# A gather ring of six slots in place of seven, with one head's query weights kept in SBUF

### Which function is being tuned?

```python
def peer_block(x, w_q, q_g, sub_keys, u_tab, v_tab):
    t = x.shape[0]
    q = rms_norm((x @ w_q).reshape(t, PEER_HEADS, PEER_DKEY), q_g).reshape(t, PEER_HEADS, 2, PEER_DHALF)
    s = jnp.einsum('thcd,hcnd->thcn', q, sub_keys).astype(jnp.float32)
    s_top, i_top = lax.top_k(s, PEER_TOPK)
    ...
    best, pos = lax.top_k(cand, PEER_TOPK)
    idx = jnp.take_along_axis(cand_idx, pos, axis=-1)
    g = jax.nn.softmax(best, axis=-1)
    u = jnp.take(u_tab, idx, axis=0)
    act = jax.nn.gelu(jnp.einsum('thkd,td->thk', u, x).astype(jnp.float32), approximate=False)
    v = jnp.take(v_tab, idx, axis=0)
    return jnp.einsum('thk,thkd->td', (g * act).astype(x.dtype), v)
```

### What was edited?

The ring has six slots in place of seven, and with it the small rings `D`, `acts`, `ge` and `wge`. `UV` keeps its size: its last 8 KB per partition hold the query weights of head 7, loaded once in tile 0. The later tiles load seven heads' weights, the sample tile seven of eight.

```diff
-RING = 7
+RING = 6
...
-        UV = sb("UV", [P, RING, 2 * DM])
+        UV = sb("UV", [P, RING + 1, 2 * DM])
...
+        wq_last = cut(uvf, RING * 2 * DM, KC, 2 * NKEY)
...
                 for e in range(heads_of(t)):
                     wait(sp, "q_ps", 8 * t + e)
-                    for s in range(2):
+                    for s in range(2 if e + 4 < EH - 1 else 1):
                         sp.dma_start(wq[:, s, :, :], a["peer_w_q"][e + 4 * s]).then_inc(sem(f"wq_in{s}"), 16)
                 return
             for e in range(EH):
...
-                sp.dma_start(wq[:, e % 2, :, :], a["peer_w_q"][e]).then_inc(sem(f"wq_in{e % 2}"), 16)
+                if e < EH - 1:
+                    sp.dma_start(wq[:, e % 2, :, :], a["peer_w_q"][e]).then_inc(sem(f"wq_in{e % 2}"), 16)
+                elif t == 0:
+                    sp.dma_start(wq_last, a["peer_w_q"][e]).then_inc(sem("wq_last_in"), 16)
...
+        def head_weights(pe, t, e, slot, loads):
+
+            if e == EH - 1:
+                pe.wait_ge(sem("wq_last_in"), 16)
+                return wq_last
+            pe.wait_ge(sem(f"wq_in{slot}"), (64 - 16 * slot) * t + 16 * loads + 16)
+            return wq[:, slot, :, :]
+
...
-                    wait(pe, f"wq_in{e % 2}", 64 * t + 16 * (e // 2) + 16)
+                    w = head_weights(pe, t, e, e % 2, e // 2)
                     for k in range(4 * r, 4 * r + 4):
-                        last = pe.matmul(bank[4][:, 0:2 * NKEY], aT[:, k, :], wq[:, e % 2, k, :], start=k == 0, stop=k == KC - 1)
+                        last = pe.matmul(bank[4][:, 0:2 * NKEY], aT[:, k, :], w[:, k, :], start=k == 0, stop=k == KC - 1)
                 else:
-                    wait(pe, f"wq_in{r}", 64 * t + 16 * e + 16)
+                    w = head_weights(pe, t, e + 4 * r, r, e)
                     for k in range(KC):
-                        last = pe.matmul(bank[4][64 * r:64 * r + 64, 0:2 * NKEY], aT[:, k, 64 * r:64 * r + 64], wq[:, r, k, :],
+                        last = pe.matmul(bank[4][64 * r:64 * r + 64, 0:2 * NKEY], aT[:, k, 64 * r:64 * r + 64], w[:, k, :],
                                          start=k == 0, stop=k == KC - 1)
```

### What did one profiled run look like?

The page is one execution under the profiler, slowest core; times in us unless marked ns, Lnnn a source line. Parts: engine busy times, 40 slices in busy tenths (PEclk is TensorE's granted clock), DMA queues, the critical chain, the costliest instruction groups (busy, mean ns, idle before and its releaser), DMA issues.

```text
span 3466.3 us, 44430 instructions
## 1 busy us (share of the span) xinstructions
PE 2588.0 (75%) x14196; PEld 1078.2 (31%) x14196; DVE 2387.7 (69%) x5442; ACT 1510.9 (44%) x4355; POOL 1258.6 (36%) x1100
## 2 busy tenths in 40 slices
PE   8997897776777677767776687677767876778766
PEld 5664553321232123312331233123312322332311
DVE  8627754786678667876787678766876687446765
ACT  1124453435444444444444444544455444544443
POOL 0001343434443444344334443444344433224243
PEclk9998998877887778778877888789867986888966
DMA  5367999999999999999999999999999999999998
GB/s 162 82 184 289 387 416 373 421 383 420 418 421 386 417 421 417 389 415 421 421 385 415 421 421 383 410 421 418 386 406 421 409 386 401 359 381 380 415 364 336
DMA packets 245201, 1314.04 MB, mean 379 GB/s; under 512 B 50871, under 2 KB 72151, under 8 KB 94555
## 3 DMA queue, kind: packets, MB, share of 16 engines
q0 software_dynamic: 156672, 1140.92, 80.7%
q1 hardware_dynamic: 74576, 158.28, 12.5%
q10 hardware_dynamic: 13722, 12.01, 1.1%
HBM read 1291.83 MB, written 17.97 MB: 378 GB/s over the span
## 4 chain that ended last, share of the span: by engine, by line
DMA 32%; PE 26%; DVE 24%; ACT 8%; issue 7%; POOL 1%; SPq 1%; DVEq 0%; POOLq 0%; ACTq 0%
DMA UV<-in_peer_uv,zone_x 27%; PE psum L1363 10%; DVE zone_z L1721 10%; PE psum L389 3%; PE psum L1264 3%; PE psum L529 2%; DMA wq<-in_cache_k 2%; ACT L1474 2%; DVE zone_x L1618 1%; DVE zone_x L1619 1%; DVE zone_x L1621 1%; ACT D L1479 1%; DVE zone_x L1620 1%; ACT wge L1476 1%; ACT zone_y L1374 1%
## 5 line engine op out<-in xcount | busy, mean ns | idle before, releaser
L1139 POOL DMA_INDIRECT UV<-in_peer_uv,zone_x x1088 | 1253.0, 1152 | 2105.4 <-PE psum L1363 1763.9
L1363 PE MATMUL psum<-UV,D 64*64 64x512 f32 x8704 | 1431.1, 750 | 761.5 <-ACT D L1479 708.1
L1721 DVE CUSTOM_DVE_ANT_0 zone_z<-UV,zone_x 128x1024 bf16<-128x1024 f32 x1088 | 1333.7, 1226 | 711.1 <-DMA UV<-in_peer_uv,zone_x 647.7
L1474 ACT ACTIVATE ge<-acts 128x1 f32<-128x1 f32 x1088 | 219.3, 202 | 1456.8 <-DVE acts L1721 1452.6
L1363 PEld LDWEIGHTS psum<-UV,D 64*64 64x64 f32 x8704 | 301.0, 155 | 1537.2 <-issue 1470.0
L1479 ACT ACTIVATE D<-id,wge 128x64 f32<-128x64 f32 x1088 | 378.4, 348 | 35.4
L1476 ACT ACTIVATE wge<-ge,zone_x 128x1 f32<-128x1 f32 x1088 | 320.6, 295 | 35.4
L1293 PE MATMUL psum<-wq,zone_z 128*128 128x256 f32 x1024 | 288.6, 432 | 1.2 <-ACT zone_z L1415 1.2
L1293 PEld LDWEIGHTS psum<-wq,zone_z 128*128 128x128 f32 x1024 | 209.5, 215 | 149.7 <-issue 116.9
L1474 ACT ACT_TABLE_LOAD x115 | 147.5, 1283 | 2.4 <-ACT vrows L661 0.4
L1264 PE MATMUL psum<-w_out_sb,zone_z 128*128 128x512 f32 x256 | 128.8, 626 | 17.9 <-DMA w_out_sb<-in_w_out 17.9
(11 more groups left out here) (305 smaller groups left out, 2285.1 us busy)
## 6 DMA issues: line engine op xcount, KB each, us to landing
wq<-in_peer_w_q SPq DMA_DIRECT2D x72, 1024.0 KB, 9.5
UV<-in_peer_uv,zone_x POOLq DMA_INDIRECT x1088, 11.7
wq<-in_cache_k SPq DMA_DIRECT2D x64, 256.0 KB, 8.3
vrows<-in_cache_v SPq DMA_DIRECT2D x64, 256.0 KB, 6.0
wq<-in_w_in SPq DMA_DIRECT2D x11, 1024.0 KB, 5.4
zone_x<-in_x_all SPq DMA_DIRECT2D x9, 512.0 KB
UV<-in_w_out SPq DMA_DIRECT2D x2, 2048.0 KB, 12.3
w_out_sb<-in_w_out SPq DMA_DIRECT2D x1, 4096.0 KB, 17.7
```

The costliest lines, as they stand in the source:

```text
L1139: pool.indirect_dma_start(out=UV[:, n % RING, :], out_offset=None, in_=table, in_offset=bass.IndirectOffsetOnAxis(ap=icur[:, t % 2, k:k + ...
L1363: ins = pe.matmul(bank[6 + r][q:q + 64, :], D[64 * r:64 * r + 64, n % RING, :], UV[64 * r:64 * r + 64, n % RING, DM + 512 * e:DM + 512 * e ...
L1474: act.activation(ge[:, j:j + 1], acts[:, j:j + 1], ACT.Gelu).then_inc(sem("gelu_done"), 1)
L1721: dve.tensor_tensor_reduce(out=junk[:, :], in0=UV[:, n % RING, 0:DM], in1=x1[:, t % 2, :], scale=1.0, scalar=0.0, op0=ALU.mult, op1=ALU.ad ...
```

### What were the times without the change?

| | before |
|---|---|
| time, median of 3 runs | 3472.05 us (3468.49 to 3473.14) |
| the profiled execution | 3468.09 us, span 3466.3 us |
| DMA | 1314.04 MB, mean 379 GB/s |
| gathers (line 1139) | 1088, 1140.92 MB |
| loads of query weights | 72, 1,024 KB each |
| busy PE, DVE, ACT, POOL | 75%, 69%, 44%, 36% |

### What was expected?

The prediction took the DMA engines to set the pace where the change acts. Minus 17 us for removed loads plus 30 us for lost look-ahead gave about plus 13 us: 3485 us, between 3450 and 3522.

### Faster or slower?

The kernel now needs 1.7% more time.

The changed kernel takes 3525.87 us (median of 3 runs, 3525.35 to 3534.39) against 3472.05 us: ratio 1.0171, 95% interval 1.0154 to 1.0188. It is slower by 54 us. Its profiled execution was its slowest one, 3534.39 us with a span of 3532.5 us, so spans differ by 66 us.

The account below looks back on a forecast made before the run.

Parts of the forecast that it names:

- The DMA engines set the pace, and a smaller ring lets the queue run dry: Where the change acts, DMA engines are busy throughout at 411 GB/s; the heads-phase queue already runs dry with seven slots.
- Half of what a gather waits for is a slot: In about one tile, the matmuls of line 1363 hold GpSimd for 196 us of the 346.
- The attention half costs nothing, since a gather takes over 8 us there from issue to landing: In the attention half the smallest issue-to-landing time is over 8 us, so one slot less leaves a queue, costing nothing.
- Three dips in a tile, each deeper by at most a gather, half of it real, 30 us: Heads phase: three dips deepen by up to 2.5 us each, at most 60 us over eight tiles; about half real, 30.
- The removed loads give 14 to 20 us: Heads phase: eight of 72 weight loads, 8.4 MB, go; 20 us at 411 to 421 GB/s, counted as 14 to 20.
- the doubt that stood beside it: In the heads phase VectorE is often over 90% busy and the rate already dips, so part of the loads may buy nothing.
- The way to the other side, 3452 us: Dips come from VectorE and TensorE lateness beyond either ring; DMA backlog absorbs lost look-ahead, 20 us show whole; faster: chance 0.30.

### Why was the prediction wrong?

The main cause of the outcome is the ring: with six slots and every weight load kept, the kernel is 2.22% slower, 77 us by that ratio. With one slot less, fewer gathers are under way when the consumers release a slot late, and the DMA engines run below their full rate for longer. The weights that now stay in SBUF gave nothing that was measured: seven slots without those eight loads ran at 1.0015 of before (0.9993 to 1.0037). The prediction said 3485 us, between 3450 and 3522; it was 3525.87. The direction and the mechanism, less look-ahead drains the DMA queue, were right; the sum was not, in both its terms: 30 us for the slot, where 77 were measured, and 17 us back for the loads, where none were measured with seven slots.

- **The DMA engines set the pace, and a smaller ring lets the queue run dry: right.** The rate fell from 379 to 370 GB/s although 8.4 MB less were moved, and VectorE's wait for gathers rose from 648 to 729 us. With five slots, the rest as before, the kernel is 7.7% slower; with six slots and one ScalarE instruction less in every step, so that a slot is held 0.32 us less, 27 us came back.
- **Half of what a gather waits for is a slot: right as a reading, but it carries no number.** GpSimd was held by the expert matmuls for 197 of 352 us in a tile before and for 183 of 362 us after, so this wait did not grow with the loss. What did change is how many issued gathers were still under way when a slot came late.
- **The attention half costs nothing, since a gather takes over 8 us there from issue to landing: this step failed, in its reading and in its conclusion.** The view behind the 8 us knew the landings of only 14 of the 48 gathers in that stretch. By the semaphore updates of all of them, each of tiles 2 to 6 of the kernel before has one that landed 6.2 to 7.0 us after its issue; in tile 3 it is the gather whose slot ScalarE's softmax makes 4.31 us late. The shortest time in the whole trace is 5.4 us, of a gather with nothing ahead of it in the queue; so less than one gather's transfer (2.5 us) was spare. The dip of 323 GB/s from 1515 us, which the prediction counted as the third of the heads phase, is this one: it lies in the attention stretch (1489 to 1611 us), and VectorE is only half busy in it. In the changed kernel 7 to 12 gathers of the stretch land within 8 us, where it had been one or two. The attention stretch of a tile went from 122 to 125 us in the changed kernel and to 127 with the ring alone, the output projection from 52 to 55 and 54.
- **Three dips in a tile, each deeper by at most a gather, half of it real, 30 us: mis-sized, 77 us were measured.** The dip at each tile's start did deepen by a full gather (DMA share 0.73 to 0.21 in 5 us), and the loss was not confined to the dips that were there: new ones opened, and time with only two gathers under way rose from 10% to 22%, when packets also took longer (335 to 339 ns for 314 to 318). A count of the old trace's dips cannot see those that are just being covered.
- **The removed loads give 14 to 20 us: failed by the doubt that stood beside it.** They fall in the heads stretch, in which VectorE is busy 83% of the time and the DMA engines have idle time; with seven slots and without them the stretch took 88 us for 87 and the DMA share went from 0.98 to 0.91. With six slots, the change as a whole (1.0171 and, again, 1.0178) came out a little below the ring alone (1.0222), which would be up to 18 us for the loads; but by the medians of its runs the ring alone is only 2.0% slower, the interval of the second measurement overlaps, and in the profiles tiles 2 to 6 last 363.5 us on average with the ring alone and 363.9 and 363.5 us in the changed kernel. Whether the loads are worth anything with six slots is left open.
- **The way to the other side, 3452 us,** needed both a harmless ring and the full price of the loads; neither held.

The Trainium skill, page "DMA: Bandwidth & Descriptors", section "Anatomy of one DMA — SWDGE (gpsimd) path", gives a DMA issued by GpSimd a fixed cost of about 2 us beside its transfer time. The trace agrees roughly: 5.4 us less 2.5 us of transfer and 0.94 us of the issuing instruction leave 2.0 us. By an estimate from these numbers, single gathers one after the other would keep the DMA engines busy for less than half of the time (2.5 of 5.4 us), which fits that the full rate was there only with three under way.

What stays open: which engine's front work holds the slots in the heads stretch. Cutting the query projection to a quarter did not speed the kernel up (1.0225), but TensorE's clock fell with it. VectorE's top-k was not taken away. Nor is the 11 us that tile 7 gained explained (467 us before, 456 after): it was 458 us with seven slots and fewer loads and 451 us with the ring alone, so neither part of the change accounts for it by itself, and it may lie in the one profile of the kernel before.

### What carries over to other kernels?

Price a buffer by what is spare when the consumers are at their latest: the shortest time from issue to landing in each stretch, less what a lone transfer needs (here 5.4 us, twice its bytes' time), against the longest delay in releasing a slot. Before relying on a smallest value, see how many of the transfers it was taken from. Where these two are level, expect more than the old dips show, and more again for the next buffer (here 77, then 190 us). A load's bytes bought nothing here where they fell in a stretch with idle DMA time; look at the stretch, not at the kernel's mean. Where a ring can't grow, shortening the time a slot is held can pay too: leaving out one instruction of 0.33 us per step was worth 27 us, the lighter ScalarE included.

### What was not expected of the hardware?

- Packets of 8 KB took 314 to 318 ns each with three or more gathers under way, 335 to 339 ns with two and 351 to 369 ns with one. So the DMA share hides part of what a thin queue costs: over tiles 2 to 6 the DMA engines were busy 352 us per tile before and 354 us after, though a megabyte less was moved.
- With the query projection cut to a quarter, TensorE's mean granted clock fell from 0.813 to 0.787; in tile 3 it was 0.70 in the stretch of heads 0 to 2, where the other kernels had 0.79 to 0.86, and over the whole kernel an expert matmul took 790 ns for 760.
- With five slots in place of seven, no work changed, the mean granted clock was 0.795 for 0.821 and an expert matmul took 784 ns for 750: with more waiting between the matmuls (TensorE idle 938 us before expert matmuls, 762 with seven slots) went a lower clock.
- Several runs of one kernel on one chip spread by 0.7% here (before: 3454.95 to 3478.35 us, 13 runs), more than in the first three runs (0.13%); differences under half a per cent need many rounds.
